# Two transformer blocks and a PEER layer on one core: borders between layers by halves and banks, an earlier mLSTM norm, two low parts on VectorE, another order of the first transfers

### What does this kernel compute?

```python
for i in range(DEPTH):                       # 2
    m = diff_attention(h, ...) if i % 2 == 0 else short_gated_conv(h, ...)
    h = layer_norm(ALPHA * h + m, ln1_g[i], ln1_b[i])
    h = layer_norm(ALPHA * h + swiglu(h, ...), ln2_g[i], ln2_b[i])
...
x = x + parallel_mixer(rms_norm_2(x, mix_norm_g[l]), ...)          # mLSTM heads and stick-breaking heads
x = x + memory_cross_attention(rms_norm_2(x, xattn_norm_g[l]), rms_norm_2(mem, mem_norm_g[l]), ...)
x = x + peer_ffn(rms_norm_2(x, ffn_norm_g[l]), peer_wq[l], peer_subkeys[l], peer_u[l], peer_v[l])
return rms_norm_2(x, final_norm_g)
```

### Which lines change?

- Borders: the first product of a stage takes all high parts of xH first and then xL, by halves of the contraction (first_cols). The last chunk of a row product finishes one bank after the other (last_piece), and so do the last two expert blocks (last_out). Two of the RMS norms and the last one square in two halves (rms_sum), and the last norm is added, scaled and stored by halves.
- The mLSTM head norms are computed at unit 6 and 10 instead of 7 and 11, on ScalarE and VectorE.
- The low parts of the last memory chunk and of the mixer's first chunk go from GpSimd to VectorE, as do those of the second and third chunk of four stages; VectorE's signature `turn_cols(..., more)` loses the loop over memory chunks.
- Start: the identity and the first weight chunk are issued by ScalarE, the fourth chunk is fetched ahead of the constants, the gains but one come later, TensorE multiplies zeros while it waits, and the first chunk's split is woven into the transposes' copies.

```diff
-    return name in POOLED or (name == "qkv" and n >= 6) or (name == "win" and n % 2 == 1) or (name in STEADY and i < NS)
+    if (name, i) in (MEMORY[-1], ("win", WIN[0])):
+        return False
+    return name in POOLED or (name == "qkv" and n >= 6) or (name == "win" and n % 2 == 1) or (name in STEADY and i < 1)
```

On TensorE, with the functions that only this diff holds:

```diff
+        def first_cols(n, bank, H, L, use):
+            wh, wl = wH[n % NS], wL[n % NS]
+            o = ps[bank][:, 0:S]
+            e.wait_ge(s_tl, 4 * use + 1)
+            for q in range(2):
+                weights(n, q)
+                e.wait_ge(s_th, 4 * use + 3 + q)
+                for k in range(4 * q, 4 * q + 4):
+                    w0 = k * 256
+                    e.matmul(o, wh[:, w0:w0 + P], H[:, k, :], start=k == 0, stop=False)
+                    e.matmul(o, wl[:, w0:w0 + P], H[:, k, :], start=False, stop=False)
+                e.wait_ge(s_tl, 4 * use + 3 + q)
+                for k in range(4 * q, 4 * q + 4):
+                    w0 = k * 256
+                    e.matmul(o, wh[:, w0:w0 + P], L[:, k, :], start=False, stop=k == KT - 1)
...
         def pair_cols(n, bank, H, L, use=None):
-            cols(n, bank, 0, 0, H, L, True, use)
+            if use is None:
+                cols(n, bank, 0, 0, H, L)
+            else:
+                first_cols(n, bank, H, L, use)
...
+            for c in range(begin, 2):
...
-                    turned(use, k)
+                    if use is not None and k % 4 == 0:
+                        e.wait_ge(s_tl, 4 * use + 3 + k // 4)
...
-            def piece(i, t, kk, begin, end):
+            def last_piece(i, t):
+                wh, wl = wH[(n + i) % NS], wL[(n + i) % NS]
+                c, ts = order[i], slice(t * P, t * P + P)
+                if t == 0:
+                    e.wait_ge(ready[c][0], ready[c][1])
+                    for kk in range(2):
+                        weights(n + i, kk)
+                for q in range(2):
+                    b = 2 * t + q
+                    for kk in range(2):
+                        w0 = kk * D + q * 512
+                        for m, (l, w) in enumerate(((H, wh), (H, wl), (L, wh))):
+                            r = e.matmul(ps[b][:, :], l[:, 2 * c + kk, ts], w[:, w0:w0 + 512], start=False, stop=kk == 1 and m == 2)
+                    if b < 3:
+                        r.then_inc(s_row, 1)
+                return r
...
-                    piece(i, t, 0, i == 0, False)
-                    r = piece(i, t, 1, False, i == len(order) - 1)
+                    if i < len(order) - 1:
+                        piece(i, t, 0, False)
+                        r = piece(i, t, 1, False)
+                    else:
+                        r = last_piece(i, t)
...
+        def idle(n):
+            for _ in range(n):
+                e.matmul(ps[3][:, :], junk[:, 0:P], junk[:, 0:512], start=True, stop=True)
+        def first_block():
+            wh, wl = wH[0], wL[0]
+            for kq in range(2):
+                e.wait_ge(s_hi, HI[0] + kq + 1)
+                for t in range(2):
+                    ts = slice(t * P, t * P + P)
+                    if kq == 0:
+                        e.wait_ge(s_tl, 4 * T_X + 2 * t + 1)
+                    for kk in range(2):
+                        k, w = 2 * kq + kk, (2 * kq + kk) * 512
+                        e.matmul(ps[t][:, :], xH[:, k, ts], wh[:, w:w + 512], start=k == 0, stop=False)
+                        e.matmul(ps[t][:, :], xL[:, k, ts], wh[:, w:w + 512], start=False, stop=False)
+                weights(0, kq)
+                for t in range(2):
+                    ts = slice(t * P, t * P + P)
+                    for kk in range(2):
+                        k, w = 2 * kq + kk, (2 * kq + kk) * 512
+                        r = e.matmul(ps[t][:, :], xH[:, k, ts], wl[:, w:w + 512], start=False, stop=False)
+            r.then_inc(s_used, 1)
+        e.wait_ge(s_eps, 1)
+        idle(10)
...
-        turn(T_X, h, lambda j, q: (s_x[j], 16))
-        whole(blocks(0, 0, (None, None), T_X))
+        for j in range(2):
+            for q in range(2):
+                e.wait_ge(s_x[j], 16)
+                for i in range(4):
+                    k = 4 * q + i
+                    r = transpose(ps[4 + 2 * j + q][:, i * P:i * P + P], h[:, j, k * P:k * P + P])
+                r.then_inc(s_tp, 1)
+            idle(3)
+        first_block()
+        whole(blocks(0, 0, (None, None), T_X, 1))
...
-                        r = e.matmul(ps[2 * t + q][:, :], l[i % NA][:, ts], w[:, q * 512:q * 512 + 512],
-                                     start=i == 0 and m == 0, stop=i == P - 1 and m == 2)
-                        if i == P - 1 and m == 2:
-                            r.then_inc(s_fo, 1)
-            if i < P - 1:
-                r.then_inc(s_vi, 1)
-        for i in range(P):
+                        r = e.matmul(ps[2 * t + q][:, :], l[i % NA][:, ts], w[:, q * 512:q * 512 + 512], start=i == 0 and m == 0, stop=False)
+            r.then_inc(s_vi, 1)
+        def last_out(b):
+            ts, qs_ = slice(b // 2 * P, b // 2 * P + P), slice(b % 2 * 512, b % 2 * 512 + 512)
+            for i in range(P - LAST, P):
+                wh, wl = uH[(P + i) % US], uL[(P + i) % US]
+                if b == 0:
+                    sig, v = expert_low(P + i)
+                    e.wait_ge(s_gL, i + 1)
+                    e.wait_ge(sig, v)
+                for m, (l, w) in enumerate(((gH, wh), (gH, wl), (gL, wh))):
+                    r = e.matmul(ps[b][:, :], l[i % NA][:, ts], w[:, qs_], start=False, stop=i == P - 1 and m == 2)
+            r.then_inc(s_fo, 1)
+        for i in range(P - LAST):
...
+        for b in range(4):
+            last_out(b)
```

On ScalarE:

```diff
+        def rms_sum(use, add, j):
+            for q in range(2):
+                e.wait_ge(s_add, 4 * add + 2 * j + q + 1)
+                e.activation(junk[:, half[q]], h[:, j, half[q]], ACT.Square, accum_out=rs[:, j, 2 * q:2 * q + 1]).then_inc(s_ac, 1)
+                t = next(own)
+                e.wait_ge(s_ac, t)
+                if q == 0:
+                    e.activation(rs[:, j, 1:2], rs[:, j, 0:1], ACT.Identity, scale=1.0 / D, bias=eps[:, 1:2]).then_inc(s_ac, 1)
+                    t = next(own)
+                    e.wait_ge(s_ac, t)
+            e.activation(rs[:, j, 3:4], rs[:, j, 2:3], ACT.Ln, scale=1.0 / D, bias=rs[:, j, 1:2]).then_inc(s_ac, 1)
+            t = next(own)
+            e.wait_ge(s_ac, t)
+            e.activation(rs[:, j, 3:4], rs[:, j, 3:4], ACT.Exp, scale=-0.5).then_inc(s_rmr, 1)
...
+        e.dma_start(ident[:, :], a["ident"]).then_inc(s_id, 16)
+        e.dma_start(raw[0][:, :], a[STREAM[0][0]][0]).then_inc(s_raw[0], 16)
...
-        turn(T_X, xH)
+        def first_part(p):
+            c = part_cols(0, p)
+            e.wait_ge(s_raw[0], 16)
+            e.activation(wH[0][:, c], raw[0][:, c], ACT.Copy).then_inc(s_hi, 1)
+        turn(T_X, xH, lambda: first_part(0))
+        first_part(1)
+        split_at[0] = 1
...
         def turn_cols(n, use, H, more=()):
-            for i in more:
+            for i in more[:1]:
...
+        split(first("dn1") + FT // 2 + 2)
...
-        split(first("dn1") + FT // 2 + 2)
...
-            if u in (7, 11):
+            if u in (6, 10):
...
-            rms(RM_XQ, h, j, (s_add, 4 * AD_XQ + 2 * j + 2))
+            rms_sum(RM_XQ, AD_XQ, j)
...
-            rms(RM_PEER, h, j, (s_add, 4 * AD_PEER + 2 * j + 2))
+            rms_sum(RM_PEER, AD_PEER, j)
...
-            e.wait_ge(s_add, 4 * AD_OUT + 2 * j + 2)
-            e.activation(pnl[:, j, :], hb[:, j, :], ACT.Square, accum_out=rs[:, j, 0:1]).then_inc(s_ac, 1)
+            for q in range(2):
+                e.wait_ge(s_add, 4 * AD_OUT + 2 * j + q + 1)
+                e.activation(pnl[:, j, half[q]], hb[:, j, half[q]], ACT.Square, accum_out=rs[:, j, 2 * q:2 * q + 1]).then_inc(s_ac, 1)
+                t = next(own)
+                e.wait_ge(s_ac, t)
+                if q == 0:
+                    e.activation(rs[:, j, 1:2], rs[:, j, 0:1], ACT.Identity, scale=1.0 / D, bias=eps[:, 1:2]).then_inc(s_ac, 1)
+                    t = next(own)
+                    e.wait_ge(s_ac, t)
+            e.activation(rs[:, j, 3:4], rs[:, j, 2:3], ACT.Ln, scale=1.0 / D, bias=rs[:, j, 1:2]).then_inc(s_ac, 1)
...
-            root(rs[:, j, 1:2], rs[:, j, 0:1], 1.0 / D, 1, s_rmr)
+            e.activation(rs[:, j, 3:4], rs[:, j, 3:4], ACT.Exp, scale=-0.5).then_inc(s_rmr, 1)
```

On VectorE:

```diff
+        e.memset(junk[:, 0:512], 0.0)
...
-        turn(T_X, xH, xL)
+        def first_part(p):
+            c = part_cols(0, p)
+            e.wait_ge(s_hi, HI[0] + p + 1)
+            e.tensor_tensor(wL[0][:, c], raw[0][:, c], wH[0][:, c].bitcast(F32), ALU.subtract).then_inc(s_lov, 1)
+        turn(T_X, xH, xL, lambda: first_part(0))
+        first_part(1)
+        split_at[0] = 1
...
-        swiglu(1, T_GU1, range(M[2], M[3]))
+        swiglu(1, T_GU1)
...
-        split(first("dn1") + FT // 2 + 2)
...
+        split(first("dn1") + FT // 2 + 2)
```

(101 more changed lines are left out.)

### Where does the old version spend its time?

How to read it: one execution, slowest core, us unless ns; L and a number is a source line. 1 busy time by engine, 2 the same in 40 slices (tenths; PEclk the granted TensorE clock), 3 DMA queues, 4 the chain that set the end, 5 groups by cost and what they waited for, 6 DMA issues and landing times.

```text
span 1737.0 us, 29518 instructions
## 1 busy us (share of the span) xinstructions
PE 1669.8 (96%) x11486; PEld 1524.0 (88%) x11486; DVE 1045.6 (60%) x1767; ACT 850.0 (49%) x1253; POOL 637.8 (37%) x799
## 2 busy tenths in 40 slices
PE   7989999999999998997999989999999999999997
PEld 6778999899899988886889989999999888888886
DVE  4565555466555546654144678899878555555555
ACT  5566444343544435564444444454455455555553
POOL 0667100060500016565642454657654322222221
PEclk9999999999999999999999999999999999999999
DMA  8334554555554555342344567666555677777774
GB/s 318 131 129 150 205 186 179 198 202 183 175 214 176 191 191 183 119 149 98 121 149 155 189 200 218 200 197 205 183 184 183 212 243 242 241 241 243 241 243 173
DMA packets 98073, 331.70 MB, mean 191 GB/s; under 512 B 10972, under 2 KB 44284, under 8 KB 79376
## 3 DMA queue, kind: packets, MB, share of 16 engines
q1 hardware_dynamic: 95904, 322.94, 55.0%
q0 software_dynamic: 2032, 6.89, 1.1%
HBM read 310.91 MB, written 18.87 MB: 190 GB/s over the span
## 4 chain that ended last, share of the span: by engine, by line
PE 87%; DVE 5%; POOL 3%; ACT 2%; DMA 2%; issue 1%; SPq 0%; DVEq 0%; ACTq 0%; POOLq 0%
PE banks L985 20%; PE banks L481 12%; PE banks L429 9%; PE banks L431 9%; PE banks L430 9%; PE banks L950 6%; PE banks L952 6%; PE banks L951 6%; PE banks L453 3%; POOL uL L2313 3%; PE banks L939 2%; PE banks L418 1%; DMA raw<-in_qkv 1%; DVE xL L1573 1%; DVE wL L1544 1%
## 5 line engine op out<-in xcount | busy, mean ns | idle before, releaser
L2276 POOL TENSOR_TENSOR wL<-raw,wH 128x256 fp32r<-128x256 f32 x392 | 296.3, 794 | 544.2 <-ACT wH L1010 544.0
L2067 DVE TENSOR_TENSOR uL<-raw,uH 128x1024 fp32r<-128x1024 f32 x192 | 240.8, 1254 | 228.7 <-ACT uH L1471 228.6
L1471 ACT ACTIVATE uH<-raw 128x1024 fp32r<-128x1024 f32 x256 | 270.1, 1056 | 166.7 <-PE banks L985 166.6
L429 PE MATMUL banks<-xH,wH 128*128 128x256 f32 x1216 | 343.3, 282 | 8.0 <-DVE xL L1573 8.0
L430 PE MATMUL banks<-xL,wH 128*128 128x256 f32 x1216 | 342.2, 281 | 0.0
L431 PE MATMUL banks<-xH,wL 128*128 128x256 f32 x1216 | 342.2, 281 | 0.0
L2313 POOL TENSOR_TENSOR uL<-raw,uH 128x256 fp32r<-128x256 f32 x256 | 234.4, 946 | 238.1 <-ACT uH L1471 238.1
L1010 ACT ACTIVATE wH<-raw 128x2048 fp32r<-128x2048 f32 (+1 forms) x154 | 269.9, 1762 | 80.4 <-PE banks L481 68.6
L950 PE MATMUL banks<-xH,uH 128*128 128x256 f32 x1024 | 296.7, 290 | 9.6 <-POOL uL L2313 9.1
L1544 DVE TENSOR_TENSOR wL<-raw,wH 128x2048 fp32r<-128x2048 f32 (+1 forms) x93 | 211.5, 2276 | 134.0 <-ACT wH L1010 133.8
L951 PE MATMUL banks<-xL,uH 128*128 128x256 f32 x1024 | 289.8, 283 | 0.0
(11 more groups left out here) (318 smaller groups left out, 2665.0 us busy)
## 6 DMA issues: line engine op xcount, KB each, us to landing
raw<-in_eu SPq DMA_DIRECT2D x128, 512.0 KB, 4.2
raw<-in_ev SPq DMA_DIRECT2D x128, 512.0 KB, 3.4
raw<-in_gu SPq DMA_DIRECT2D x44, 1024.0 KB, 4.8
raw<-in_dn SPq DMA_DIRECT2D x22, 1024.0 KB, 4.7
gelu_scratch<-st SPq DMA_DIRECT2D x128, 128.0 KB, 4.0
st<-gelu_scratch SPq DMA_DIRECT2D x128, 128.0 KB, 3.3
raw<-in_win SPq DMA_DIRECT2D x14, 1024.0 KB, 4.8
raw<-in_qkv SPq DMA_DIRECT2D x12, 1024.0 KB, 7.4
```

Source lines behind the costliest of these rows:

```text
L429: e.matmul(o, wh[:, w0:w0 + P], H[:, k, :], start=k == 0, stop=False)
L1471: e.activation(uH[n % US][:, :], raw[k // 2][:, (k % 2) * UW:(k % 2) * UW + UW], ACT.Copy).then_inc(s_uh, 1)
L2067: e.tensor_tensor(uL[n % US][:, :], raw[k // 2][:, (k % 2) * UW:(k % 2) * UW + UW], uH[n % US][:, :].bitcast(F32), ALU.subtract).then_inc( ...
L2276: r = e.tensor_tensor(wL[n % NS][:, d], raw[n % NR][:, d], wH[n % NS][:, d].bitcast(F32), ALU.subtract)
```

### How long did it take before?

| what | value |
|---|---|
| time, median of three runs | 1741.61 us |
| the profiled execution's own time | 1738.3 us |
| its span | 1737.0 us |
| TensorE (PE) busy | 1669.8 us, 96% |
| VectorE (DVE), ScalarE (ACT), GpSimd (POOL) busy | 1045.6, 850.0, 637.8 us |
| chain that ended last, by engine | PE 87%, DVE 5%, POOL 3%, ACT 2%, DMA 2% |
| low part of weights on GpSimd, one 128x256 piece | 0.794 us |
| one low part of 128x2048 on VectorE | 2.276 us |

### What did the forecast say?

TensorE was taken as the bound, busy 1669.8 of 1737.0 us; gains of 6.5 + 2 + 2.5 + 5 + 4 = 20 us, taken as 17 because other waits would meet some, gave 1724 us, between 1714 and 1734.

### Faster or slower?

The edit saved 1.0% of the run time.

The kernel takes 1721.82 us, median of five runs (1719.99 to 1728.58), against 1740.86 us of the kernel before on the same chip: a ratio of 0.990, 95% interval 0.9876 to 0.9924, some 19 us. The profiled execution took 1719.99 us with a span of 1718.4; TensorE is busy for 1673.0 us of it (97%).

The account below looks back on a forecast made before the run.

Parts of the forecast that it names:

- borders: Borders between layers: first products begin on the high parts and norms at two borders start sooner; 6.5 us counted.
- mLSTM norms: At the two mLSTM joins, which wait 5.5 us for normalised heads: the norm one unit sooner wins 2 us.
- two low parts: Two low parts TensorE waits 3.1 us for move to VectorE, 2.3 us each instead of 8 on GpSimd: 2.5 us.
- start: Kernel start: first product at about 9 us instead of 12.16, slow clock given back, next chunks then the limit; 5 us.
- end: After the last matmul: banks finished one by one leave about 6 us of work instead of 9.7; 4 us.
- Only TensorE's waits can be won: Whole kernel: TensorE's products stay untouched, so only some 67 us of its waiting can be won.
- Letting the first product start on the high parts: At six borders the first product begins one VectorE subtraction earlier, about 1 us each.
- the gain of 0.4 us more at each of the two norm borders: At the two norm borders bank 2 is finished and added sooner, perhaps 0.4 us more each.
- the step of earlier first transfers: At the start, earlier transfers of x and the first chunk help bring the first product to about 9 us.
- giving back the slow clock: At the start, a TensorE kept busy helps end the slow first matmuls, 0.66 us against 0.39 later.
- The way to the other side: VectorE falls behind at borders with GpSimd's former low parts, start stays transfer-bound; only end and high parts pay: 1735 us.

### Why the time was right and the borders and the mLSTM norm were not

The time of 1721.82 us lies near the forecast 1724 and inside 1714 to 1734. The forecast added up five gains (borders 6.5 us, mLSTM norms 2, two low parts 2.5, start 5, end 4) and took off 3 as met by other waits. Two of the five missed by about 5 us each, in opposite ways, so it is in part luck that the sum came out so close. The largest single cause of the measured gain is the earlier mLSTM norm, 7.2 of the 18.6 us between the two profiled spans; the stretch up to the mixer gave 4.5, the start 4.4 and the end 3.8.

- **Only TensorE's waits can be won: right.** Its products did not change (1669.8 us busy before, 1673.0 after, 5.7 us of products of zeros among them), and the gain of 18.6 us between the spans is waits and slow-clock time.
- **mLSTM norms one unit sooner, 2 us counted: too small, and the main cause of the gain.** From the score product ahead of the joins to the last row product the kernel takes 27.1 us instead of 34.3. With this norm alone put back it takes 35.3. (The kernel then took 1729.73 us, 0.9923 of the kernel before against 0.990 with the whole change; the intervals overlap, so the stretch is the evidence and not the median.) The step that failed was to count only a part of the 5.5 us that TensorE waits at the two joins for the normalised heads. All of it went, because the heads are now written 2.3 and 1.3 us before their transposes come up; and behind the first wait of 3.8 us TensorE's clock had been low (0.53 granted from 793.8 to 797 us before), so that the transposes and first row products took 3.9 us instead of 2.5.
- **Borders, 6.5 us counted: about 1.2.** Letting the first product start on the high parts worked as counted at the conv and at the second SwiGLU (0.96 and 0.90 us), and 1.9 of the 4.5 us ahead of the mixer go to it together with VectorE's new order there (4.52 less the 2.6 that the two low parts cost when put back). At the first SwiGLU the gain of 0.50 us is not the border's: from the start of the last row product to the first product it took 10.2 us instead of 9.5, as a layer-norm scaling lasted 4.71 us beside GpSimd's work. In four runs with their edits elsewhere that scaling lasted 1.9 us and the border 8.3. The step that failed was the gain of 0.4 us more at each of the two norm borders, ahead of cross-attention and of PEER. Both became longer, 6.2 to 6.7 and 6.5 to 6.9 us, and with the stages behind them lost 0.46 + 0.38 + 0.39 + 1.87 = 3.1 us. At cross-attention GpSimd's low parts held up one scaling for 2.573 us; with those pieces left out the border takes 4.4 us. They ran beside this norm before the change too (longest scaling 1.216 us), so what grew is the price of the meeting, and it hangs on how the two fall together: 1.21 us and a border of 5.0 with the mLSTM norms put back, 1.22 and 6.0 with the constants and gains back in front. At PEER a low part that moved to VectorE comes ahead of the adds: with it on GpSimd the border takes 5.6 us. The 1.87 us are the stage behind PEER's border, at a low clock (0.60 from 872 to 876 us); some 1.3 of them are not fixed by the change, as that stage took 53.2 us here and 51.8 and 51.9 in two runs with the same code at this place.
- **The two low parts on VectorE, 2.5 us: gross right, net half.** Put back on GpSimd, they cost 2.6 us up to the mixer's first product, and give back 1.3 us behind it, where VectorE is late with the gates' weights when it also makes the two low parts. The reason, that TensorE waits for the slower GpSimd, held before the change (3.1 us). When the two were put back it was only 0.9 us, and more came from GpSimd holding up VectorE's layer norm while it made them (two shifts in 6.31 us instead of 1.41).
- **The start, 5 us: right in size (4.4), wrong in its first reason.** The first product came at 10.66 us and not at 9, since the step of earlier first transfers failed: the first chunk's split begins at 9.55 us, when the chunk has landed, against 9.80 before, and the second half of x is waited for until 8.93 us. And giving back the slow clock was worth nothing that shows: without the products of zeros the clock is low again, and the transposes of q, which the chain from the fourth weight chunk's landing leads to, start at 40.11 us, inside the 39.8 to 40.9 us with the zeros. What the start is worth is that chunk's landing: with constants and gains ahead of it again, those transposes start at 44.34 us, as they did before the change (44.84).
- **The end, 4 us: right (3.84).** From the last matmul to the end it is 5.9 us instead of 9.7.
- **The way to the other side,** VectorE falling behind at a border with GpSimd's low parts, was seen in kind: it did at PEER's border, by 1.25 us, too little to decide the time.

Open stays what makes the clock fall behind PEER's border: it fell behind waits of 2.74 and 0.48 us ahead of the transposes and also, with the low part on GpSimd, behind waits of 1.47, 0.48 and 0.48 us; before, with 2.15 and 0.48 us, it did not. In three other runs the eight transposes behind the same wait of 2.74 us still ran at the higher level.

### What carries over to other kernels?

A wait on the bottleneck engine costs more than its length where its clock falls behind it (here 5.5 us of waits were worth some 7), and moving the operation that ends it one unit of the loop ahead can remove the whole of it. When work moves between VectorE and GpSimd, look at what the other engine does in those microseconds: both norm borders here became longer, one because an operation of VectorE met GpSimd's work, the other because one more low part queued up on VectorE. At this start, which transfers limit, the bytes ahead of the last chunk that is waited for counted (3.9 us), and a faster clock at the first products was lost.

### What did the runs show of the hardware that was not expected?

- An operation of VectorE with two operands in SBUF can be held up by several of GpSimd's elementwise operations in a row: a scaling of 128x512 took 2.573 us instead of 0.74 while GpSimd made low parts, and ended 0.55 us after the last of these; once those were left out it took 0.74. The size is not fixed: at the same place the longest scaling took 1.21 us in two other runs. A layer-norm scaling of 128x1024 took 4.71 us at 155.54 us, against 1.28 where GpSimd is idle. The adds, which read one operand from PSUM, kept 0.69 us through the same stretch of GpSimd's work. The Trainium skill states the contention in "GPSIMD Engine Reference", section 8, Key points: GpSimd shares its SBUF interfaces with VectorE and contends with VectorE instructions that have two SBUF inputs. The trace agrees, with 2.573 against 0.74 us.
- TensorE's clock stood at its lower level (1.2 of 2.4 GHz) in stretches behind its waits: 0.53 granted after the join that waited 3.77 us before the change, 0.51 from 800 to 803 us after the 3.27 us at cross-attention, where 16 transposes took 3.48 us; with that wait at 1.44 us the eight of a half took 1.32. The longest wait alone does not tell: at this border waits of 1.80 and 0.48 us before the change left the clock at 1.00, and 1.86 and 0.48 us, with the constants and gains back in front, brought it to 0.50.
